# Attention bias of a decoder trunk copied from rows in SBUF, one transfer per head and part

## The edit

The table in HBM and its store go. SyncE waits for the rows in SBUF and copies each head and part of 28 query rows by a transfer of its own, 24 per group instead of 3, straight from the head's row on one partition. The rows move to the place of `stack` and `pool_maps`, so these two are fetched after attention, on GpSimd's queue ahead of `taps`. ScalarE no longer waits for the store before it writes `k_t`.

```diff
-    bias_dram = nc.dram_tensor("bias_dram", [NH, BAND_ROW], F32)
...
+    stack_at = place_at[0]
+    bias_by_head = place("bias_by_head", [P, BAND_ROW])
+    bias_rows_end = place_at[0]
+    place_at[0] = stack_at
     stack = place("stack", [P, BAND])
     pool_maps = place("pool_maps", [P, DG, T_MLP[1]])
...
-    k_t_at = place_at[0]
-    bias_by_head = place("bias_by_head", [P, BAND_ROW])
-    place_at[0] = k_t_at
     k_t = place("k_t", [P, NKV, KEYS])
...
                 if g == 0:
-                    sp.wait_ge(bias_stored, 16)
+                    sp.wait_ge(bias_built, 1)
                 if g < BIAS_SLOTS:
                     sp.wait_ge(bias_masked, g + 1)
                 else:
                     sp.wait_ge(biased, 2 * (g - BIAS_SLOTS + 1))
 
-                for first in range(0, WIN, PART):
-                    band = bias[g % BIAS_SLOTS][first:first + PART, :, KEYS - WINDOW - first - PART:KEYS - 1 - first]
-                    src = bass.AP(tensor=bias_dram, offset=g * GROUP * BAND_ROW, ap=[[1, PART], [BAND_ROW, GROUP], [1, PAD + WINDOW]])
-                    sp.dma_start(band, src).then_inc(bias_landed[g % BIAS_SLOTS], 16)
+                for h in range(GROUP):
+                    for first in range(0, WIN, PART):
+                        band = bias[g % BIAS_SLOTS][first:first + PART, h:h + 1, KEYS - WINDOW - first - PART:KEYS - 1 - first]
+                        src = bass.AP(tensor=bias_by_head, offset=(g * GROUP + h) * BAND_ROW, ap=[[BAND_ROW, 1], [1, PART], [1, PAD + WINDOW]])
+                        sp.dma_start(band, src).then_inc(bias_landed[g % BIAS_SLOTS], 16)
...
-            pool.wait_ge(bias_built, 1)
-            pool.dma_start(bias_dram.ap(), bias_by_head[0:NH, :]).then_inc(bias_stored, 16)
...
             pool.dma_start(sink[0:WIN, :], sink_in).then_inc(sinks_landed, 16)
-            pool.dma_start(stack[:], stack_in).then_inc(taps_landed, 16)
-            pool.dma_start(pool_maps[0:T_POOL], pool_maps_in).then_inc(taps_landed, 16)
...
-                pool.wait_ge(bias_landed[g % BIAS_SLOTS], 16 * BIAS_PARTS * (g // BIAS_SLOTS + 1))
+                pool.wait_ge(bias_landed[g % BIAS_SLOTS], 16 * GROUP * BIAS_PARTS * (g // BIAS_SLOTS + 1))
...
             pool.wait_ge(o_lo, 2 * NKV)
+            pool.dma_start(stack[:], stack_in).then_inc(taps_landed, 16)
+            pool.dma_start(pool_maps[0:T_POOL], pool_maps_in).then_inc(taps_landed, 16)
             pool.dma_start(taps[:], taps_in).then_inc(taps_landed, 16)
...
                     act.wait_ge(k_turned, 1)
-                    act.wait_ge(bias_stored, 16)
```

More of the change, by code:

```diff
@@ L189, in build_trunk @@
     ident = place("ident", [P, P])
+    stack_at = place_at[0]
+    bias_by_head = place("bias_by_head", [P, BAND_ROW])
+    bias_rows_end = place_at[0]
+    place_at[0] = stack_at
     stack = place("stack", [P, BAND])
     pool_maps = place("pool_maps", [P, DG, T_MLP[1]])
+    assert bias_rows_end <= place_at[0]
     flags = place("flags", [P, 4])
@@ L289, in build_trunk @@
         squared, ssq_done, rstd_ready = sem("squared"), sem("ssq_done"), sem("rstd_ready")
-        table_multiplied, bias_built, bias_stored = sem("table_multiplied"), sem("bias_built"), sem("bias_stored")
+        table_multiplied, bias_built = sem("table_multiplied"), sem("bias_built")
         head_ssq_filled, bias_masked = sem("head_ssq_filled"), sem("bias_masked")
```

## What the kernel has to compute

```python
# layer 0: sliding-window attention (window 128), 32 heads, 4 KV heads, head dim 64; D = 2048
s = jnp.einsum('bnqkgd,bnskd->bnkgqs', q, kb) * (HEAD_DIM ** -0.5)
bias = rel_bias[:, _t5_band_buckets()]        # one value per head and distance query - key
s = jnp.where(mask, s + bias, NEG_INF)        # valid: 0 <= distance < 128 and key position >= 0
m = jnp.maximum(jnp.max(s, axis=-1, keepdims=True), sink)
p = jnp.exp(s - m)
p = p / (jnp.sum(p, axis=-1, keepdims=True) + jnp.exp(sink - m))
# then x += (p @ v) @ w_o;  x += gated MLP with a causal conv of width 3 (D_FF = 5632)
# layer 1: x += pooling mixer (trailing means over 2/4/8/16 tokens, a map per group); x += gated MLP
```

## Baseline

| what | value |
|---|---|
| median of 3 runs | 921.74 us (920.99 to 983.37) |
| profiled execution, its own time / span of the slowest core | 922.32 us / 920.5 us |
| TensorE busy | 888.8 us, 97% |
| VectorE, ScalarE, GpSimd busy | 74%, 64%, 11% |
| moved by the DMA engines | 300.73 MB, mean 327 GB/s |
| SyncE's queue (q1), share of the 16 engines' span | 98.0% |
| chain that ended last | PE 61%, DMA 30%, DVE 4%, ACT 3% |
| weight unit: issue to landing, median | 9.4 us |
| bias transfers | 12 of 135.6 KB |

### Its profile

One profiled execution on the slowest core, in us unless ns is written; L12 is line 12 of the kernel. 1 busy time (PEld: TensorE's weight loads), 2 busy tenths in 40 slices (PEclk: granted clock), 3 DMA queues, 4 the chain that ended last, 5 costly groups with the idle time before them and its releaser, 6 DMA issues.

```text
span 920.5 us, 10147 instructions; the slowest of 8 cores (916.0 to 920.5 us)
## 1 busy us (share of the span) xinstructions
PE 888.8 (97%) x3722; PEld 525.6 (57%) x3722; DVE 685.4 (74%) x834; ACT 589.9 (64%) x671; POOL 102.2 (11%) x153
## 2 busy tenths in 40 slices
PE   8989999999999999999999998899999999999897
PEld 5655666655565655656655565655555555554445
DVE  2869888777787787787687777558778878666767
ACT  2657777586666666676565767356666766656655
POOL 3362520700000000000000004420000000000000
PEclk9989999999999999999999999799999999999999
DMA  8999999999999999999999999999999999999996
GB/s 249 307 312 326 307 337 334 326 343 334 337 331 330 341 329 339 335 338 331 325 336 338 333 330 342 342 318 341 329 340 327 334 330 337 337 335 334 335 340 198
DMA packets 45352, 300.73 MB, mean 327 GB/s; under 512 B 5171, under 2 KB 8175, under 8 KB 9336
## 3 DMA queue, kind: packets, MB, share of 16 engines
q1 hardware_dynamic: 44904, 299.43, 98.0%
q0 software_dynamic: 400, 0.67, 0.3%
HBM read 299.79 MB, written 0.29 MB: 326 GB/s over the span
## 4 chain that ended last, share of the span: by engine, by line
PE 61%; DMA 30%; DVE 4%; ACT 3%; issue 1%; SPq 1%; POOL 1%; ACTq 0%
DMA raw<-in_w_units 27%; PE ps L967 14%; PE ps L968 14%; PE ps L969 14%; PE ps L957 13%; DMA raw<-in_w_last 3%; DVE w_lo L692 2%; ACT w_hi L487 2%; PE ps L1155 1%; PE ps L980 1%; PE ps L981 1%; PE ps L1084 1%; PE ps L1086 1%; PE ps L1066 1%; PE ps L1208 1%
## 5 line engine op out<-in xcount | busy, mean ns | idle before, releaser
L692 DVE TENSOR_TENSOR w_lo<-raw,w_hi 128x2048 fp32r<-128x2048 f32 x227 | 521.8, 2311 | 124.5 <-ACT w_hi L487 121.8
L487 ACT CAST w_hi<-raw 128x2048 fp32r<-128x2048 f32 x227 | 430.5, 1903 | 128.1 <-DMA raw<-in_w_units 87.7
L967 PE MATMUL ps<-w_hi,h_win 128*84 128x512 f32 (+2 forms) x596 | 249.0, 418 | 7.6 <-DVE w_lo L692 7.6
L968 PE MATMUL ps<-w_lo,h_win 128*84 128x512 f32 (+2 forms) x596 | 236.9, 398 | 0.0
L969 PE MATMUL ps<-w_hi,h_win 128*84 128x512 f32 (+2 forms) x596 | 236.1, 396 | 0.0
L957 PE MATMUL ps<-raw,h_whole 128*84 128x512 f32 (+2 forms) x400 | 179.9, 592 | 0.0
L967 PEld LDWEIGHTS ps<-w_hi,h_win 128*84 128x84 f32 (+2 forms) x596 | 87.3, 147 | 67.8 <-DVE w_lo L692 14.2
L969 PEld LDWEIGHTS ps<-w_hi,h_win 128*84 128x84 f32 (+2 forms) x596 | 87.0, 146 | 52.0 <-issue 1.5
L968 PEld LDWEIGHTS ps<-w_lo,h_win 128*84 128x84 f32 (+2 forms) x596 | 87.1, 146 | 51.7 <-issue 8.1
L957 PEld LDWEIGHTS ps<-raw,h_whole 128*84 128x84 f32 (+2 forms) x400 | 58.0, 146 | 93.0 <-issue 85.1
L967 PE MATMUL ps<-w_hi,g_hl 128*82 128x512 f32 x176 | 72.9, 414 | 1.9 <-DVE w_lo L692 1.8
(11 more groups left out here) (157 smaller groups left out, 664.3 us busy)
## 6 DMA issues: line engine op xcount, KB each, us to landing
raw<-in_w_units SPq DMA_DIRECT2D x260, 1024.0 KB, 9.4
raw<-in_w_last SPq DMA_DIRECT2D x21, 1024.0 KB, 9.4
x_all<-in_x SPq DMA_DIRECT2D x4, 424.0 KB, 12.3
bias<-bias_dram SPq DMA_DIRECT2D x12, 135.6 KB
raw<-in_w_last SPq DMA_DIRECT2D x4, 256.0 KB, 7.4
taps<-in_taps POOLq DMA_DIRECT2D x1, 352.0 KB, 9.0
out<-x_half SPq DMA_DIRECT2D x2, 128.0 KB, 1.8
pool_maps<-in_pool_maps POOLq DMA_DIRECT2D x1, 84.6 KB, 8.0
```

What stands on the lines that cost most here:

```text
L487: nc.scalar.copy(w_hi[:, s % HI_SLOTS], raw[u % LO_SLOTS][:]).then_inc(hi_split, 1)
L692: nc.vector.tensor_tensor(w_lo[u % LO_SLOTS][:], raw[u % LO_SLOTS][:], w_hi[:, s % HI_SLOTS].bitcast(F32), ALU.subtract).then_inc(lo_split, 1)
L967: nc.tensor.matmul(o, hi, w_hi[:, hi_at, k, :], start=(first and k == 0), stop=False)
L968: nc.tensor.matmul(o, hi, w_lo[lo_at][:, k, :], start=False, stop=False)
```

## Measured

Change in run time: +5.2%.

| kernel | median us | runs |
|---|---|---|
| before | 921.8 | 920.99 to 983.37 |
| changed | 970.52 | 970.18 to 971.96 |

The changed kernel takes 1.052 times as long (95% interval 1.051 to 1.054), 48.7 us more. The 926 us forecast and its range to 944 us miss it. Some executions of any kernel take some per cent longer, mostly with a lower granted clock on one die; such ones (983.37 us counts among them) are left out of ratios with an interval, but not out of medians.

The account below looks back on a forecast made before the run. The weight stream was taken to set the end. Group 1's 3 us, plus 2 us for groups 2 and 3, minus 1 us for bias reads leaving HBM, made about 4 us more: 926 us, range 916 to 944.

Parts of the forecast that it names:

- What bounds the kernel: End of the kernel: the weight stream sets it; microseconds lost in attention come back, gains are soon capped by slots.
- What takes the time: SyncE in attention: issues ahead of the next weights, 24 copies taking 7.9 us a group, 6 us more than before.
- The price of one issue: SyncE's queue: a copy of 28 runs was taken to cost 0.33 us, like a weight load.
- The unfavourable case: Attention's four groups: each copy costs SyncE 0.6 us, engines idle 18.7 us, 940.4 us; slower by over 2%, chance 0.21.
- The queued work: DMA queue in attention: 10.9 us of work hides a group's issues, 6.2 us in group 1 in the slower case.
- 2 us to fill the engines again: Group 1, issued from 40 to 48 us: engines run dry for 1 us, then need some 2 us to fill.
- The small terms: Store's wait binds nothing; late pooling maps and stack have time before the first conv; bias reads leaving HBM count 1 us.
- I count 1 us: DMA engines: 1.66 MB of bias reads leave HBM, 5 us at 327 GB/s, but the same runs remain; 1 us gained.

## Afterwards

### Why the prediction was wrong

The main cause of the 48.7 us: 96 small copies, each of which holds SyncE's queue for 0.74 us, stand in four blocks ahead of the next weight loads. The blocks hold the queue 79.0 us in place of 7.7 us, and each outlasts the weights under way, so the DMA engines stand idle for 44.6 us.

- **What bounds the kernel: right.** The prediction said that the weight stream sets the end and that what the stream loses in attention comes back at the end. Up to 207 us the changed kernel had moved 47.69 MB instead of 65.34 MB, 52.7 us at 335 GB/s; it ended 48.7 us later.
- **What takes the time: right in kind.** It said that the cost is the issue of 24 transfers per group on SyncE, ahead of the next weights, and that it counts beyond the work already queued. With the same 96 copies spread among the weight loads the kernel took 932.86 us, in blocks of 24 it took 971.75 us, and the kernel before 924.91 us on that chip.
- **The price of one issue: wrong, and this decided.** "My estimate for a copy of 28 runs is the latter", 0.33 us, the price of a weight load; it measured 0.737 us. A weight load was no guide to it, nor is the number of runs: with one run in place of 28 an issue took 0.646 us, with 84 runs 0.75 us at least, and with the same 28 runs from HBM 0.42 us. The unfavourable case took 0.6 us, the price of a large transfer, as the ceiling of a small one and came to 940.4 us; its sum with 0.737 us gives 31.9 us of loss, 953.6 us, outside the range by this price alone.
- **The queued work: right, with the filling counted too seldom.** The prediction let 10.9 us of queued work hide a block and 6.2 us in group 1. With the blocks as measured that is 18.9 - 10.9 = 8.0, 20.6 - 6.2 = 14.4, 19.5 - 10.9 = 8.6 and 20.1 - 10.9 = 9.2 us, together 40.2 us. It counted 2 us to fill the engines again once, for group 1; counted for each of the four, which is my addition after the result, the sum is 48.2 us against 48.7. The same sum gives 20.5 us for 24 transfers per group from HBM, where the bytes missing up to 207 us were worth 18.2 us.
- **The small terms.** The store and the late maps cost nothing that shows: with the other parts of the change kept and 3 copies per group the ratio was 0.991 (0.987 to 0.994), 8.6 us less, of which bias not moved accounts for 4.4 us. "I count 1 us" for the bias reads that leave HBM was never tested, as no run had SBUF reads without extra issues.

By the Trainium skill, "DMA: Bandwidth & Descriptors", in the table of instruction costs by generation in the section "Why a DMA increments its semaphore by 16 and not by 1", a copy instruction takes 512 sequencer cycles on what the table calls previous generations. With the 1.2 GHz that the Trainium skill, "Trainium Kernel Development and Optimization", section "NeuronCore Architecture", gives SyncE, that is an estimate of 0.43 us. The trace is near it for 28 runs from HBM (0.39 to 0.42 us) and differs for a weight load (0.33 us) and for a source in one partition of SBUF (0.74 us); the measurement decides. By that figure a group would take 10.3 us, which the queued work hides but for 4.1 us in group 1, and with 2 us to fill again the loss would be about 6 us, far too little.

Open stays why a copy out of SBUF costs 0.32 us more to issue than one out of HBM, and whether a source over several partitions would cost less: it wasn't tried. How the loss divides between number and source is only estimated, from runs on different chips: of the 17.65 MB missing up to 207 us, 6.10 MB (18.2 us) are missing with 24 transfers from HBM too, and the other 11.55 MB (34.5 us) go with the source in SBUF. In time, 24 transfers from HBM gave a ratio of 1.014 (1.005 to 1.024) on a chip where TensorE hid a part.

### What to carry to other kernels

Before a transfer is cut into many, multiply their number by the price of one issue, read from the nearest transfer of the same kind of source, and set the product against the work that stands queued behind it: here 24 copies, 18.9 to 20.6 us, against 10 us. If the copies have to be many, spread them among the loads so that a load still goes out in about the time that the engines take for one (four copies per load left the engines at 94 to 100%, six at 76 to 78%). The Trainium skill, "DMA: Bandwidth & Descriptors", section "Rules for kernel authors", asks to coalesce many small transfers, which under 64 KB are mostly overhead. This trace agrees for its 17 KB copies, where the overhead was SyncE's time and not the engines'. But three copies of a head joined into one of 84 runs, 69 KB, from the same partition did not help (ratio 1.045, some issues 8.5 us long): whether joining pays has to be read from the issues.

### What the runs showed of the hardware

- The issue of a copy depends on where it reads: 0.42 us from HBM (0.39 us on one core) and 0.74 us from one partition of SBUF, both of 28 runs of 620 bytes, and hardly on its size: 0.65 us for one run, 0.75 us for 84 runs of 844 bytes.
- With copies of 84 runs out of one partition the engines moved 35 GB/s, 40% busy, and single issues took up to 8.5 us.
- Inside a block, once the queued weights were through, the engines were 17% busy at 22 GB/s with copies of 28 runs (42 to 48 us of the changed kernel) and 1% busy with copies of one run, while SyncE issued without a pause longer than some 0.04 us:

```profile
42.00:48.00 6.00, 6.00 (x27) 3.93 (x26) 2.40 (x4) 0.00 (x0) 2.58 (x13) 1.00 0.17 22
```
